# Attention values as the stationary operand on column halves, with the branch coefficients spread by products

## The diff under test

The value product swaps its operands: half the value columns (one head) are stationary, the turned probabilities move, and the two heads write the two partition halves of the bank, in turn. The output is then features by tokens, so the coefficient of a token lies along the free axis: a product of the coefficients, read as a stationary operand with stride 0, with the identity spreads them over the partitions, ScalarE keeps them, and VectorE multiplies. VectorE makes the coefficients ahead of the next unit's maxima and copies turned probabilities between the two maxima. In `values_and_mix` the turns to features fall away; the token factor of the norm is made from sums over partitions on TensorE and spread in the same way, in place of ScalarE's squares in `decode_scores`. The gains come from columns that are already loaded, not from rows.

```diff
-        weighted = sb("weighted", [P, 4, KVH, 2, HEAD])
+        weighted, spread_out = sb("weighted", [P, 4, 2, P]), sb("coefficients_spread", [P, 2, 2, P])
...
                 last.then_inc(turned, 1)
 
-            def product(u, k):
-                n = 2 * u + k
-                g, i, kind, first, tiles = units[u]
-                pe.wait_ge(kept_act, n + 1)
-                pe.wait_ge(kept_dve, second_banks(n + 1))
+            def spread(u):
+                pe.wait_ge(coefficient_ready, u + 1)
                 if u == FREE_AT:
                     pe.wait_ge(blocks_kept, STEPS)
                 if u >= FREE_AT:
                 elif u >= 1:
                     pe.wait_ge(weighed, u)
                 o = value_bank(u)
-                at = k * (4 * HEAD - HEAD)
+                for c in range(1 + is_near(u)):
+                    for k in range(KVH):
+                        last = nc.tensor.matmul(o[k * HEAD:(k + 1) * HEAD, (2 + c) * P:(3 + c) * P],
+                                                coefficient[:, u % 2, k, c:c + 1].to_broadcast([P, HEAD]),
+                                                m.identity[:], start=True, stop=True, skip_group_check=True)
+                last.then_inc(coefficient_turned, 1)
+            def product(u):
+                g, i, kind, first, tiles = units[u]
+                o = value_bank(u)
+                pe.wait_ge(coefficient_kept, u + 1)
+                pe.wait_ge(kept_act, 2 * u + 2)
+                pe.wait_ge(kept_dve, second_banks(2 * u + 2))
                 v, column = (m.kv_b, 128) if is_near(u) else (m.kv_a, 384)
                 for t in range(tiles):
-                    last = nc.tensor.matmul(o[:, at:at + P], probs_t[:, k, t], v[:, first + t, column:column + P],
-                                            start=t == 0, stop=t == tiles - 1)
+                    for k in range(KVH):
+                        last = nc.tensor.matmul(o[k * HEAD:(k + 1) * HEAD, 0:P],
+                                                v[:, first + t, column + k * HEAD:column + (k + 1) * HEAD],
+                                                probs_t[:, k, t], start=t == 0, stop=t == tiles - 1, skip_group_check=True)
                 if is_near(u):
-                    at += P
-                    last = nc.tensor.matmul(o[:, at:at + P], probs_t[0:BLOCKS, k, tiles],
-                                            m.vc_prompt[0:BLOCKS, 0:P], start=True, stop=True)
+                    for k in range(KVH):
+                        last = nc.tensor.matmul(o[k * HEAD:(k + 1) * HEAD, P:2 * P],
+                                                m.vc_prompt[0:BLOCKS, k * HEAD:(k + 1) * HEAD],
+                                                probs_t[0:BLOCKS, k, tiles], start=True, stop=True, skip_group_check=True)
                 last.then_inc(product_done, 1)
 
             for u in range(U + 1):
                 compress(u)
+                if u >= 2:
+                    product(u - 2)
                 if u >= 1:
                     turn(u - 1, 0)
-                if u >= 2:
-                    product(u - 2, 1)
                 if u < U:
                     scores(u)
                 if u >= 1:
                     turn(u - 1, 1)
-                    product(u - 1, 0)
-            product(U - 1, 1)
+                    spread(u - 1)
+            product(U - 1)
 
...
+            def keep_coefficients(u):
+                c = 1 + is_near(u)
+                act.wait_ge(coefficient_turned, u + 1)
+                copy(spread_out[:, u % 2, 0:c], value_bank(u)[:, 2 * P:(2 + c) * P].rearrange(
+                    "p (c q) -> p c q", c=c)).then_inc(coefficient_kept, 1)
 
             for i in range(QUADS):
                 split_high(i)
                     keep_blocks(h - 1)
                 for i in chunks_of(u):
                     split_high(i)
+                if u >= 1:
+                    keep(u - 1, 1)
+                    keep_coefficients(u - 1)
                 if u < U:
                     exponentials(u, 0)
                 if h < STEPS and r:
                     tanh(h, r - 1)
-                if u >= 1:
-                    keep(u - 1, 1)
                 if u < U:
                     exponentials(u, 1)
                     keep(u, 0)
...
+                out = m.q_a[:, g, i * P:(i + 1) * P]
                 slc, near = weighted[:, (u - 1) % 4], weighted[:, u % 4]
                 pool.wait_ge(weighed, u + 1)
-                nc.gpsimd.tensor_tensor(out, slc[:, :, 0], near[:, :, 0], ALU.add).then_inc(added, 1)
+                nc.gpsimd.tensor_tensor(out, slc[:, 0], near[:, 0], ALU.add).then_inc(added, 1)
                 pool.wait_ge(added, u)
-                nc.gpsimd.tensor_tensor(out, out, near[:, :, 1], ALU.add).then_inc(added, 1)
...
-            def weigh(u):
+            def coefficients(u):
                 g, i = units[u][:2]
                 first, c = (1, 2) if is_near(u) else (0, 1)
...
                 dve.wait_ge(inverse_ready, u + 1)
                 gate = m.gates[:, i].rearrange("p (k g c) -> p k g c", k=KVH, g=GQA)[:, :, g, first:first + c]
                 nc.vector.tensor_tensor(mine, mine, gate, ALU.mult).then_inc(coefficient_ready, 1)
-                dve.wait_ge(coefficient_ready, u + 1)
-                dve.wait_ge(product_done, 2 * u + 2)
+            def weigh(u):
+                c = 1 + is_near(u)
+                dve.wait_ge(product_done, u + 1)
                 if u >= 4:
                     dve.wait_ge(added, 2 * ((u - 4) // 2 + 1))
-                o = value_bank(u).rearrange("p (k c d) -> p k c d", k=KVH, c=2)[:, :, 0:c, 0:HEAD]
-                nc.vector.tensor_tensor(weighted[:, u % 4, :, 0:c], o, mine.rearrange("p k (c a) -> p k c a", a=1)
-                                        .to_broadcast([P, KVH, c, HEAD]), ALU.mult).then_inc(weighed, 1)
+                o = value_bank(u)
+                nc.vector.tensor_tensor(weighted[:, u % 4, 0:c], o[:, 0:c * P].rearrange("p (c q) -> p c q", c=c),
+                                        spread_out[:, u % 2, 0:c],
+                                        ALU.mult).then_inc(weighed, 1)
...
                 if 2 <= u < FREE_AT + 2:
                     weigh(u - 2)
+                if u >= 1:
+                    coefficients(u - 1)
                 if u < U:
                     maximum(u, 0)
+                if u >= 1:
+                    keep(u - 1, 1)
+                if u < U:
                     maximum(u, 1)
                 if u >= FREE_AT + 2:
                     weigh(u - 2)
-                if u >= 1:
-                    keep(u - 1, 1)
                 if h < STEPS and r:
                     twice_silu(h, r - 1)
                 if u < U:
...
             exponentials(0, 0, cmp[:, 0:N_CMP_D])
-            for i in range(QT):
-                if i:
-                    act.wait_ge(squared, i)
-                nc.scalar.activation(m.bank[7].rearrange("p (g f) -> p g f", g=GQA), m.q_a[:, :, i * P:(i + 1) * P],
-                                     ACT.Square, accum_out=m.row_sums[:, i:i + 1]).then_inc(squared, 1)
-            act.wait_ge(squared, QT)
-            nc.scalar.activation(m.row_sums[:, 0:QT], m.row_sums[:, 0:QT], ACT.Sqrt, scale=1.0 / NSA,
-                                 bias=m.vectors[:, V_EPS:V_EPS + 1]).then_inc(squared, 1)
             act.wait_ge(barred_ready, 1)
...
-            def turn(i):
-                pe.wait_ge(scaled, i + 1)
-                if i >= OUT_BANKS:
-                    pe.wait_ge(high_ready, i - OUT_BANKS + 1)
-                    pe.wait_ge(low_ready, i - OUT_BANKS + 1)
-                for c in range(4):
-                    last = nc.tensor.transpose(m.bank[i % OUT_BANKS][:, c * P:(c + 1) * P],
-                                               m.q_a[:, c, i * P:(i + 1) * P], m.identity[:])
-                last.then_inc(turned, 1)
+            def sum_squares():
+                for i in range(QT):
+                    for g in range(GQA):
+                        pe.wait_ge(prompt_squared, g + 1)
+                        last = nc.tensor.matmul(m.bank[0][:, i:i + 1], m.prompt_squares[:, g, i * P:(i + 1) * P],
+                                                m.mean_weights[:, 0:1], start=g == 0, stop=g == GQA - 1)
+                last.then_inc(prompt_summed, 1)
+            def spread_factors():
+                pe.wait_ge(inverted, 1)
+                for i in range(QT):
+                    last = nc.tensor.matmul(m.bank[1 + i // 4][:, (i % 4) * P:(i % 4 + 1) * P],
+                                            m.row_sums[:, i:i + 1].to_broadcast([P, P]), m.identity[:],
+                                            start=True, stop=True)
+                last.then_inc(factors_spread, 1)
...
                         slot = m.value_slots[b]
                         nc.tensor.matmul(o, m.slc_t[:, t, heads], slot[:, t // 2, (t % 2) * P:(t % 2 + 1) * P],
                                          start=False, stop=False)
```

(127 more changed lines are left out.)

## The program it belongs to

```python
o_cmp, p_cmp = compressed_attention(q_a, kv_blocks, qpos)
top_idx, sel_ok = select_blocks(p_cmp, qpos, kvs_all.shape[1])
o_slc = selected_attention(q_a, kvs_all, top_idx, sel_ok, qpos)
...
o_win = window_attention(q_a, kv_ext, win_kpos, qpos, win_prefix.shape[1])
o_nsa = (gate_a[:, :, 0] * o_cmp + gate_a[:, :, 1] * o_slc + gate_a[:, :, 2] * o_win)
o_nsa = o_nsa.reshape(B, T, NSA_WIDTH).astype(h.dtype)
...
mix = jnp.concatenate([rms_norm(o_nsa, norm_nsa_out), o_hg], axis=-1)
h = h + mix @ w_out
```

## Where the time went without the edit

| what | value |
| --- | --- |
| median of 3 executions | 2249.94 us (2248.28 to 2250.41) |
| profiled execution | 2260.24 us, span 2258.5 us |
| busy, whole span | PE 2017.6 us, PEld 1873.9, DVE 987.7, ACT 661.8, POOL 49.7 |
| prompt attention | about 620 to 1173 us |
| decode scores | about 1173 to 1205 us |
| values and mix | about 1205 us to 1235 us |

### Profiler output for the unedited kernel

How to read it: one execution, slowest core, us unless ns; L and a number is a source line. 1 busy time by engine, 2 the same in 40 slices (tenths; PEclk the granted TensorE clock), 3 DMA queues, 4 the chain that set the end, 5 groups by cost and what they waited for, 6 DMA issues and landing times. The chain is left out here.

```text
span 2258.5 us, 35786 instructions
## 1 busy us (share of the span) xinstructions
PE 2017.6 (89%) x13417; PEld 1873.9 (83%) x13417; DVE 987.7 (44%) x2164; ACT 661.8 (29%) x1419; POOL 49.7 (2%) x89
## 2 busy tenths in 40 slices
PE   3987989886799999999776999999999999999885
PEld 3976868665688888888655999999999999999885
DVE  6223743215355555554556453332233322335545
ACT  4211511220334444443443333320122101213442
POOL 2000000000000000000000000000000000000000
PEclk9988999897799999999997999999999999999998
DMA  3110022224211112211336111111111111111112
GB/s 117 37 38 1 0 66 65 79 87 136 97 44 39 38 43 76 70 29 39 104 104 221 47 38 47 46 47 43 41 46 46 46 47 47 46 35 42 54 36 85
DMA packets 117380, 133.91 MB, mean 59 GB/s; under 512 B 16313, under 2 KB 97234, under 8 KB 116186
## 3 DMA queue, kind: packets, MB, share of 16 engines
q1 hardware_dynamic: 107866, 124.69, 17.6%
q10 hardware_dynamic: 9408, 7.88, 1.1%
HBM read 121.18 MB, written 15.53 MB: 61 GB/s over the span
## 5 line engine op out<-in xcount | busy, mean ns | idle before, releaser
L321 PE MATMUL banks<-normed_high,dense_high 128*128 128x344 f32 x1248 | 401.0, 321 | 13.6 <-DVE ple_result L2326 11.2
L322 PE MATMUL banks<-normed_low,dense_high 128*128 128x344 f32 x1248 | 398.8, 320 | 0.0
L323 PE MATMUL banks<-normed_high,dense_low 128*128 128x344 f32 x1248 | 398.7, 319 | 0.0
L321 PEld LDWEIGHTS banks<-normed_high,dense_high 128*128 128x128 f32 x1248 | 234.7, 188 | 16.7 <-DVE ple_result L2326 13.2
L321 PE MATMUL banks<-xn_high,dense_high 128*128 128x344 f32 x720 | 234.4, 326 | 11.1 <-DVEq L307 11.1
L303 ACT ACTIVATE dense_high<-dense_raw 128x1024 fp32r<-128x1024 f32 (+2 forms) x91 | 89.2, 981 | 527.6 <-PE banks L323 497.4
L322 PEld LDWEIGHTS banks<-normed_low,dense_high 128*128 128x128 f32 x1248 | 234.5, 188 | 0.3 <-issue 0.2
L323 PEld LDWEIGHTS banks<-normed_high,dense_low 128*128 128x128 f32 x1248 | 234.7, 188 | 0.0
L322 PE MATMUL banks<-xn_low,dense_high 128*128 128x344 f32 x720 | 233.0, 324 | 0.0
L323 PE MATMUL banks<-xn_high,dense_low 128*128 128x344 f32 x720 | 232.8, 323 | 0.0
L1279 PE MATMUL banks<-cache_high,compress_w_high 128*128 128x256 f32 x512 | 153.5, 300 | 12.6 <-DVE cache_low L1511 12.6
(11 more groups left out here) (362 smaller groups left out, 3661.8 us busy)
## 6 DMA issues: line engine op xcount, KB each, us to landing
dense_raw<-in_w_gate_up SPq DMA_DIRECT2D x44, 512.0 KB, 3.7
kv_a<-in_cache_cmp SPq DMA_DIRECT2D x256, 64.0 KB, 1.9
key_slot<-in_slc_k SPq DMA_DIRECT2D x128, 64.0 KB, 1.8
dense_raw<-in_w_down SPq DMA_DIRECT2D x16, 512.0 KB, 3.5
value_slot<-in_slc_v SPq DMA_DIRECT2D x80, 64.0 KB, 1.8
x_chunk<-in_x SPq DMA_DIRECT2D x8, 516.0 KB, 3.7
h<-in_x SPq DMA_DIRECT2D x1, 4128.0 KB, 13.9
out_y<-result SPq DMA_DIRECT2D x8, 516.0 KB, 3.0
```

Source lines behind the costliest of these rows:

```text
L321: self.nc.tensor.matmul(out, self.high[:, s, k], high[:, k, cols(g)], start=k == 0, stop=False)
L322: self.nc.tensor.matmul(out, self.high[:, s, k], low[:, k, cols(g)], start=False, stop=False)
L323: last = self.nc.tensor.matmul(out, self.low[:, s, k], high[:, k, cols(g)], start=False, stop=k == n - 1)
```

## Forecast, written ahead of the run

TensorE was taken to bound attention during compression, afterwards a chain from scores over maxima and exponentials to the next scores. Sum: 2249.94 - 35 (with compression) - 20 (without) + 5 (values and mix) = 2200 us, range 2178 to 2224.

## Timing with the edit

The edit cost 1.7% of the run time.

The changed kernel takes 2290.36 us (median of 4, 2286.47 to 2291.13) against 2250.18 us before (median of 4, 2248.28 to 2254.65). The ratio is 1.0172, 95% interval 1.0153 to 1.0191, about 40 us more. The traces account for those 26 us; where the other 14 of the medians' difference lie, they don't show.

A forecast was written before the change was run, and what follows sets the result against it.

The forecast's parts named there:

- net about 35 us, if the chain doesn't take over: Attention with compression: 50 us saved on value products less about 16 us for spreading, unless the scores-maxima-exponentials chain becomes the bound.
- its way to a slower kernel: Halves don't overlap, weight loads limiting; spread comes on top, new waits hold TensorE, mix loses 8 us: about 2262 us, chance 0.04.
- the halves of the value product overlap: Attention with compression: two column halves in turn work side by side, halving value products of some 108 us.
- 50 saved on value products: Attention with compression: value products, some 108 us by their count, should halve, saving 50 us.
- 16 spent on the spread: Attention with compression: spreading the coefficients adds some six instructions a unit, about 16 us.
- The stretch without compression: Attention after compression ends: 6 us gained a unit, about 96 us in all against some 123; about 20 us gain remain.
- SyncE's slot loads: Attention without compression: loads issued from 1051.23 until 1152.7, before which the block can't end, leaving about 20 us of gain.
- Values and mix: Phase after the decode scores: gets 5 us longer, as products, root, spread and a copy stand ahead of VectorE's scaling.
- The sums of squares: Values and mix: 64 TensorE instructions with full weight loads, 7 us or more, ahead of VectorE's scaling.
- the squares removed from the decode scores: Decode scores: the removed squares lay beside VectorE's chain, so their removal gives nothing.

## Review

### Why the prediction was wrong

The prediction was 2200 us (2178 to 2224), faster with a chance of 0.93; measured were 2290.36 us.

- Main cause: TensorE waits in front of the spread. The spread product stands in TensorE's list ahead of the next unit's compression, and VectorE makes the coefficients behind sums, low parts and the weighing of the unit before. In the stretch with compression TensorE waited 55.9 us for them, in 42 waits; its idle time there went from 19.6 to 60.1 us and the stretch from 444.3 to 487.1 us. With nothing changed but VectorE's order, weighing and coefficients ahead of sums and low parts, that wait disappeared, the stretch took 414.8 us and the kernel 2220.55 us, 0.9833 times the kernel before. With the spread behind the next compression instead, it took 2234.51 us.
- The step that failed is "net about 35 us, if the chain doesn't take over", the sum for the stretch with compression: the stretch got 42.8 us longer. The sum put the spread's wait for the coefficients at nothing, and it came to 55.9 us. It added up TensorE's work in a stretch that TensorE bounds, and put a chain only between scores, maxima and exponentials. The chain that took over runs from a turn through VectorE's list to the coefficients, the spread, the compression and back to the next turn, and it puts the compression, which covered VectorE's list before, behind that list. The prediction spoke of waits of this kind only in its way to a slower kernel (about 2262 us), as a consequence of halves that don't overlap. Both lists were in the diff, and the kernel before already had 19.0 us of waits for the weighing at that place in TensorE's list; there one more value product stood between the first turn and the wait.
- The wait cost more than its length. TensorE's same instructions took 426.9 us of busy time at a granted clock of 0.95, and 405.7 us at 0.99 once the wait was gone, most of the difference in the compression products behind the wait.
- That the halves of the value product overlap was right: 72.7 us busy in place of 145.2. The Trainium skill, in TensorEngine Tiling (Array Packing), "When to Use Tiling", gives column tiling of two for a stationary operand 64 wide; this trace agrees, with 24 instructions in 1.53 us after against 16 in 1.95 before.
- That TensorE's work in this stretch would shrink by 35 us (50 saved on value products, 16 spent on the spread) was too much. With the wait gone, its busy time was 405.7 us against 424.4 before, 18.7 us less: about 40 us saved on value products (384.6 us busy in a kernel without any spread, which leaves gates and softmax totals out) and about 21 us for the spread. The stretch took 29.5 us less than before all the same, near to 35, but this is partly luck: about 10 us of it are idle time (19.6 to 9.3 us) that the sum didn't contain.
- The stretch without compression came out at the predicted size, 19.2 us less against 20, but not for the predicted reason, and this is luck. Its 16 units were estimated at 96 us, with SyncE's slot loads as the bound that leaves only 20 us of the gain. The units themselves took 105.3 us: GpSimd's last addition ended at 1197.45, 0.29 us ahead of the next phase, and the loads had been issued by 1196.54. With VectorE's order changed, the loads were issued by 1125.43, and the next phase still started only at 1129.42, 0.29 us behind the last addition, with 108.1 us for the stretch.
- Values and mix was right in mechanism and too small: 5 us more predicted, 8.7 measured (28.7 to 37.4), with VectorE waiting 16.44 us for the root of the sums. The sums of squares were priced at 7 us or more; 58 of their 64 instructions took 11.87 us, 0.20 us each, at a granted clock of 0.53. What the price left out is that clock: 0.20 x 0.53 is 0.11 us, an estimate for full clock, and with it 64 instructions take the 7 us.
- That the squares removed from the decode scores would give nothing was near: 30.5 to 29.1 us.

### What to carry to other kernels

A small product that needs a fresh result of another engine must not stand in front of a long piece of work that needs nothing: ask of each new item in an engine's list what now has to wait behind it, and what stands ahead of its input in the other engine's list. A sum of an engine's busy times holds only while its list is never blocked. Here the same work took 2290 or 2220 us by where two short VectorE steps stood.

### What was not expected of the hardware

- With 42 waits of at most 3.5 us in the stretch with compression, its granted clock was 0.95 of full speed, a mean between the two levels of 1.2 and 2.4 GHz; before it was 0.99. Behind one wait of 2.32 us TensorE worked at 0.50 for a while, though it then had no gaps. That the lost clock goes with the waits is shown by the run with VectorE's order changed, where the waits for the coefficients were gone and it was 0.99 again.
- VectorE's list and TensorE's held to their order strictly: VectorE made coefficients at 885.4 whose exponentials had ended at 880.4, and TensorE's compression stood behind a spread that waited for them. The Trainium skill, PSUM — Partial Sum Buffer, "Engine vs sequencer instructions", calls the queues of ScalarE, VectorE and GpSimd strict FIFO and has TensorE's matmuls start in program order; the traces agree for VectorE and TensorE, the 55.9 us of waits being the number.
- A product with one moving column and a full 128 x 128 float32 stationary operand took 0.20 us per instruction (58 in 11.87 us, at a granted clock of 0.53); one with 128 moving columns took 0.12 us in the kernel before (16 in 1.95 us, at 1.00). Scaled to full clock the first comes to 0.11 us, an estimate: one moving column is then hardly cheaper than 128.
